# Expert rows written plainly into four places per token and summed at the end, instead of added in memory

## The edit

The four results of a token no longer share one row of an accumulator. Each (token, choice) pair has a row of its own in a DRAM tensor of 2048 rows, and an expert's results are written there without addition. The table now holds 4 x token + choice; VectorE derives the gather's row numbers from it in three more operations. Unfilled slots name a row past the end of the tensor, and both indirect transfers leave such rows out. The gather buffers are set to zero once beforehand, and the spare rows in DRAM are gone. h plus b2 stays in SBUF. At the end the four rows of each token are read back, GpSimd adds rows 2 and 3, and VectorE adds rows 0, 1 and that sum to h.

```diff
-    pair[:, :, :, 0] = (np.arange(P)[:, None] + P * np.arange(MT)[None, :])[:, :, None]
+    pair[:, :, :, 0] = TOPK * (np.arange(P)[:, None] + P * np.arange(MT)[None, :])[:, :, None] + np.arange(TOPK)
...
-    spare[:, :, :, 0] = T + np.arange(32)[:, None, None] + 32 * (np.arange(NQ) % TT)[None, :, None]
+    spare[:, :, :, 0] = TOPK * T + np.arange(32)[:, None, None] + 32 * (np.arange(NQ) % TT)[None, :, None]
...
-    acc_dram = dram("acc_dram", [(T + SPARE) * 4, QR], F32)
+    y_dram = dram("y_dram", [T * TOPK * 4, QR], F32)
...
+    y_rows_of = y_dram.rearrange("(t k c) n -> t k (c n)", k=TOPK, c=4)
+    y_back = [view(ring, slot(2 * m), TOPK, D) for m in range(MT)]
...
@@ SyncE, the end
         for m in range(MT):
-            sp.dma_start(xs[:, m, :], acc_rows[m * P:(m + 1) * P, :]).then_inc(x_tile_in[m], 16)
+            for k in range(0, TOPK, 2):
+                sp.dma_start(y_back[m][:, k:k + 2, :], y_rows_of[m * P:(m + 1) * P, k:k + 2, :]).then_inc(x_tile_in[m] if k == 0 else y_tile_in[m], 16)
@@ GpSimd
+        pool.wait_ge(pe_h, 2 * MT)
+        for n in range(2):
+            nc.gpsimd.memset(xg[n], 0.0).then_inc(xg_zeroed, 1)
...
         def gather(n, idx):
 
             for t in range(TT):
                 pool.indirect_dma_start(out=xg[n][:, t, :], out_offset=None, in_=xt_dram,
-                                        in_offset=bass.IndirectOffsetOnAxis(ap=idx[:, t:t + 1], axis=0)).then_inc(xg_in[n], 16)
-
-        def add_rows(n, idx):
+                                        in_offset=bass.IndirectOffsetOnAxis(ap=idx[:, t:t + 1], axis=0),
+                                        bounds_check=T * 4 - 1, oob_is_err=False).then_inc(xg_in[n], 16)
+
+        def put_rows(n, idx):
 
             for t in range(TT):
-                pool.indirect_dma_start(out=acc_dram, out_offset=bass.IndirectOffsetOnAxis(ap=idx[:, t:t + 1], axis=0),
-                                        in_=y_sb[n][:, t, :], in_offset=None, compute_op=ALU.add).then_inc(y_out[n], 16)
+                pool.indirect_dma_start(out=y_dram, out_offset=bass.IndirectOffsetOnAxis(ap=idx[:, t:t + 1], axis=0),
+                                        in_=y_sb[n][:, t, :], in_offset=None,
+                                        bounds_check=T * TOPK * 4 - 1, oob_is_err=False).then_inc(y_out[n], 16)
...
-        def add_expert(n, e, at, again=True):
+        def put_expert(n, e, at, stored):
 
             pool.wait_ge(y_ready, e + 2)
-            if again:
-                pool.wait_ge(y_out[1 - n], (e + n) * 24)
+            if stored is not None:
+                pool.wait_ge(y_out[n], stored)
...
@@ GpSimd, the end
-        for m in range(MT):
+        for m in range(MT + 1):
+            if m < MT:
+                pool.wait_ge(y_tile_in[m], 16)
+                nc.gpsimd.tensor_tensor(y_back[m][:, 2, :], y_back[m][:, 2, :], y_back[m][:, 3, :], ALU.add).then_inc(y_pair, 1)
+            if m == 0:
+                continue
+            m -= 1
             pool.wait_ge(sumsq_x, AT_END + m + 1)
@@ ScalarE
-        for m in range(MT):
-            act.wait_ge(b2_added, m + 1)
-            act.dma_start(acc_rows[m * P:(m + 1) * P, :], xs[:, m, :]).then_inc(acc_in, 16)
...
-            act.wait_ge(x_tile_in[m], 32)
+            act.wait_ge(h_done, 3 * m + 3)
@@ VectorE
+        def rows_of(v, x_rows, y_rows):
+            V.tensor_scalar(y_rows, v, 4.0, ct[:, K_QTR:K_QTR + 1], ALU.mult, ALU.add).then_inc(idx_xy_ready, 1)
+            dve.wait_ge(idx_xy_ready, 1)
+            st.alone(V.tensor_scalar(v, v, 0.25, -0.375, ALU.mult, ALU.add))
+            st.alone(V.tensor_scalar(v, v, ROUND, -ROUND, ALU.add, ALU.add))
+            V.tensor_scalar(x_rows, v, 4.0, ct[:, K_QTR:K_QTR + 1], ALU.mult, ALU.add).then_inc(idx_xy_ready, 1)
+
         dve.wait_ge(tab_in, 64)
-        V.tensor_scalar(idx4, tab[:, :, :, 0], 4.0, ct[:, K_QTR:K_QTR + 1], ALU.mult, ALU.add).then_inc(idx4_ready, 1)
+        rows_of(tab[:, :, :, 0], idx_x, idx_y)
...
-        for m in range(MT):
+        def whole(m):
+
+            dve.wait_ge(b2_added, MT)
+            for k in range(3):
+                dve.wait_ge(x_tile_in[m], 32)
+                if k == 2:
+                    dve.wait_ge(y_pair, m + 1)
+                V.tensor_tensor(xs[:, m, :], xs[:, m, :], y_back[m][:, k, :], ALU.add).then_inc(h_done, 1)
+                dve.wait_ge(h_done, 3 * m + k + 1)
+
+        for m in range(MT + 1):
+            if m < MT:
+                whole(m)
+            if m == 0:
+                continue
+            m -= 1
             dve.wait_ge(rstd_ready, AT_END + m + 1)
             V.scalar_tensor_tensor(xt[:, m, :], xs[:, m, :], rstd[:, m:m + 1], gain_l, ALU.mult, ALU.mult).then_inc(out_ready, 1)
```

More of the change, by code:

```diff
@@ L43 @@
 OVW = 24
-SPARE = CAP
 ROUND = 12582912.0
@@ L228, in build @@
     b1_sel = [sb(f"b1_sel{n}", 32, BF16) for n in range(2)]
-    ints = sb("ints", 192, I32)
+    ints = sb("ints", 288, I32)
     drow_i, over_i = ints[:, 0:16], ints[:, 16:16 + 2 * OVW + 1]
     drow_by = drow_i.rearrange("p (m k) -> p m k", m=MT)
-    idx4 = view(ints, 68, TT, E)
-    idx_g, idx_s = [ints[:, 164 + 3 * n:167 + 3 * n] for n in range(2)], [ints[:, 170 + 3 * n:173 + 3 * n] for n in range(2)]
-    idx_ov = ints[:, 176:179]
+    idx_x, idx_y = view(ints, 68, TT, E), view(ints, 164, TT, E)
+    idx_g, idx_s = [ints[:, 260 + 3 * n:263 + 3 * n] for n in range(2)], [ints[:, 266 + 3 * n:269 + 3 * n] for n in range(2)]
+    idx_ov = [ints[:, 272 + 3 * n:275 + 3 * n] for n in range(2)]
     tabs = sb("tabs", 2 * TT * E + 2 * TT + 2 * MT * TOPK)
@@ L241, in build @@
     gT = view(uT_sb, 0, T)
-    zeros = view(at_sb, 2 * D, D)
     waits_passed = sem("waits_passed")
-    zeros_ready, spare_zeroed = sem("zeros_ready"), sem("spare_zeroed")
+    xg_zeroed = sem("xg_zeroed")
     gains_in, wr_in, b1f_in, b1_ready, b1_selected, xt_ready, xt_stored, pe_xt, xtT_ready, pe_lg = map(sem, (
         "gains_in", "wr_in", "b1f_in", "b1_ready", "b1_selected", "xt_ready", "xt_stored", "pe_xt", "xtT_ready", "pe_lg"))
-    ex_in, ex_ready, sel_ready, pe_pos, rows_ready, table_ready, spare_in, placed, tab_in, idx4_ready = map(sem, (
-        "ex_in", "ex_ready", "sel_ready", "pe_pos", "rows_ready", "table_ready", "spare_in", "placed", "tab_in", "idx4_ready"))
-    g_all_ready, pe_gT, gT_ready, pe_b2, b2_added, acc_in = map(sem, ("g_all_ready", "pe_gT", "gT_ready", "pe_b2", "b2_added", "acc_in"))
+    ex_in, ex_ready, sel_ready, pe_pos, rows_ready, table_ready, spare_in, placed, tab_in, idx_xy_ready = map(sem, (
+        "ex_in", "ex_ready", "sel_ready", "pe_pos", "rows_ready", "table_ready", "spare_in", "placed", "tab_in", "idx_xy_ready"))
+    g_all_ready, pe_gT, gT_ready, pe_b2, b2_added = map(sem, ("g_all_ready", "pe_gT", "gT_ready", "pe_b2", "b2_added"))
     chunk_in = [sem(f"chunk_in{c}") for c in range(SLOTS)]
@@ L257, in build @@
     expert_steps = sem("expert_steps")
+    y_tile_in = [sem(f"y_tile_in{m}") for m in range(MT)]
+    y_pair, h_done = sem("y_pair"), sem("h_done")
     out_ready, out_stored = sem("out_ready"), sem("out_stored")
@@ L313, in build @@
     w_o = view(ring, slot(4), KT, D)
-    xt_dram = dram("xt_dram", [(T + SPARE) * 4, QR], F32)
-    acc_dram = dram("acc_dram", [(T + SPARE) * 4, QR], F32)
+    xt_dram = dram("xt_dram", [T * 4, QR], F32)
+    y_dram = dram("y_dram", [T * TOPK * 4, QR], F32)
     tab_dram = dram("tab_dram", [32 * NQ * E, 2], F32)
     xt_rows = xt_dram.rearrange("(t c) n -> t (c n)", c=4)
-    acc_rows = acc_dram.rearrange("(t c) n -> t (c n)", c=4)
+    y_rows_of = y_dram.rearrange("(t k c) n -> t k (c n)", k=TOPK, c=4)
+    y_back = [view(ring, slot(2 * m), TOPK, D) for m in range(MT)]
     tab_by = tab_dram.rearrange("(p q e) v -> p q e v", p=32, q=NQ)
@@ L516, in _ @@
         pool.sem_inc(pad_ready, 1)
[L518 to L521, removed]
         base = st.end()
@@ L588, in _ @@
         pool.wait_ge(xt_stored, 16 * MT)
-        pool.wait_ge(pe_h, 2 * MT)
-        pool.wait_ge(idx4_ready, 1)
+        pool.wait_ge(xg_zeroed, 2)
+        pool.wait_ge(idx_xy_ready, 2)
         def gather(n, idx):
@@ L608, in gather_expert @@
                 passed(pool)
-            nc.gpsimd.tensor_copy(idx_g[n].unsqueeze(2), idx4[:, :, bass.ds(e, 1)]).then_inc(idx_ready, 1)
+            nc.gpsimd.tensor_copy(idx_g[n].unsqueeze(2), idx_x[:, :, bass.ds(e, 1)]).then_inc(idx_ready, 1)
             pool.wait_ge(idx_ready, at)
@@ L612, in gather_expert @@
             gather(n, idx_g[n])
-        def add_expert(n, e, at, again=True):
+        def put_expert(n, e, at, stored):
             pool.wait_ge(y_ready, e + 2)
-            if again:
-                pool.wait_ge(y_out[1 - n], (e + n) * 24)
+            if stored is not None:
+                pool.wait_ge(y_out[n], stored)
             passed(pool)
-            nc.gpsimd.tensor_copy(idx_s[n].unsqueeze(2), idx4[:, :, bass.ds(e, 1)]).then_inc(idx_ready, 1)
```

(34 more changed lines are left out.)

## The computation

```
h = h + mixed @ w_out
logits = rms_norm(h, norm_ffn) @ w_router + b_router       # 512 real tokens, 32 experts
top_val, top_idx = top_k(logits, 4);  gates = softmax(top_val)
for each expert e, for its tokens:
    hid = xn[toks] @ w1[e] + b1[e]                          # 1024 -> 2048
    glu = min(hid[:, :1024], 7);  lin = clip(hid[:, 1024:], -7, 7)
    act = glu * sigmoid(1.702 * glu) * (lin + 1)
    y[toks] += gate * (act @ w2[e] + b2[e])                 # 1024 -> 1024
out = rms_norm(h + y, norm_final), without the meta tokens
```

## Where the time went without the edit

| | us |
|---|---|
| median of 3 runs | 2051.39 (2047.43 to 2053.39) |
| profiled execution, its own time | 2050.28 |
| its span | 2048.6 |
| TensorE matmul busy | 1918.3 (94%) |
| VectorE busy | 411.1 (20%) |
| ScalarE busy | 269.2 (13%) |
| GpSimd busy | 352.8 (17%) |
| first gather issued | 929.7 |
| last matmul ends | 2020.9 |

### Profiler output for the unedited kernel

The page is one execution under the profiler, slowest core; times in us unless marked ns, Lnnn a source line. Parts: engine busy times, 40 slices in busy tenths (PEclk is TensorE's granted clock), DMA queues, the critical chain, the costliest instruction groups (busy, mean ns, idle before and its releaser), DMA issues.

```text
span 2048.6 us, 37127 instructions
## 1 busy us (share of the span) xinstructions
PE 1918.3 (94%) x15825; PEld 899.2 (44%) x15825; DVE 411.1 (20%) x835; ACT 269.2 (13%) x561; POOL 352.8 (17%) x397
## 2 busy tenths in 40 slices
PE   7899999799999999946999999999999999999994
PEld 5366656344444444442344444343444444443432
DVE  2425443433320000041110101010111101010101
ACT  2202201222210000010011011111010111101101
POOL 3000000000021000033113131312222131313113
PEclk8999999899999999957999999999999999999997
DMA  3222220002032221435899999999999999999975
GB/s 114 85 62 62 62 61 13 13 13 51 8 108 81 75 73 52 172 124 218 305 405 390 407 398 408 398 407 399 406 400 402 404 399 406 398 407 398 407 296 181
DMA packets 153286, 484.97 MB, mean 237 GB/s; under 512 B 14017, under 2 KB 78625, under 8 KB 120433
## 3 DMA queue, kind: packets, MB, share of 16 engines
q1 hardware_dynamic: 101824, 434.45, 53.6%
q0 software_dynamic: 21648, 33.09, 6.9%
q10 hardware_dynamic: 29776, 16.91, 2.9%
HBM read 464.60 MB, written 19.96 MB: 237 GB/s over the span
## 4 chain that ended last, share of the span: by engine, by line
PE 92%; DVE 2%; DMA 2%; POOL 1%; issue 1%; ACT 0%; SPq 0%; POOLq 0%; DVEq 0%
PE PS L360 38%; PE PS L1431 33%; PE PS L1443 16%; PE PS L1415 1%; PE PS L1424 1%; PE PS L1408 1%; DMA ring<-in_w_in 1%; PE PS L1258 1%; PE PS L1359 1%; POOL tab_dram L582 1%; PE PS L1478 0%; DMA x_sb<-acc_dram 0%; PE PS L1384 0%; DVE at_sb L1055 0%; PE PS L1248 0%
## 5 line engine op out<-in xcount | busy, mean ns | idle before, releaser
L1431 PE MATMUL PS<-ring,mix_sb 128*32 128x512 f32 x6144 | 675.6, 595 | 0.0
L1431 PEld LDWEIGHTS PS<-ring,mix_sb 128*32 128x32 f32 x6144 | 197.3, 110 | 436.3 <-issue 430.7
L1443 PE MATMUL PS<-ring,hm_sb 128*32 128x256 f32 x6144 | 337.4, 379 | 0.9 <-ACT hm_sb L785 0.9
L360 PE MATMUL PS<-uT_sb,ring 128*128 128x512 f32 (+1 forms) x736 | 291.9, 552 | 6.8 <-DMA ring<-in_w_in 3.3
L1443 PEld LDWEIGHTS PS<-ring,hm_sb 128*32 128x32 f32 x6144 | 199.6, 110 | 146.0 <-issue 18.5
L1162 DVE TENSOR_SCALAR hm_sb<-PS 128x768 f32<-128x768 f32 x32 | 30.6, 958 | 928.3 <-PE PS L1431 928.3
L360 PEld LDWEIGHTS PS<-uT_sb,ring 128*128 128x128 f32 x736 | 137.4, 205 | 156.8 <-issue 156.8
L601 POOL DMA_INDIRECT acc_dram<-hm_sb,ints x96 | 151.8, 1581 | 47.3 <-POOL ints L620 23.9
L360 PE MATMUL PS<-ring 128*128 128x129 f32 (+4 forms) x592 | 146.3, 378 | 12.2 <-DVE ring L986 5.4
L620 POOL COPY ints<-ints 128x3 int32 (+1 forms) x32 | 5.9, 185 | 737.0 <-ACT hm_sb L796 737.0
L360 PEld LDWEIGHTS PS<-ring 128*128 128x128 f32 (+1 forms) x592 | 82.9, 193 | 72.8 <-issue 50.2
(11 more groups left out here) (247 smaller groups left out, 1140.8 us busy)
## 6 DMA issues: line engine op xcount, KB each, us to landing
ring<-in_w SPq DMA_DIRECT2D x384, 1024.0 KB, 9.5
ring<-in_w_in SPq DMA_DIRECT2D x8, 1024.0 KB, 5.4
ring<-in_w_in ACTq DMA_DIRECT2D x14, 512.0 KB, 3.9
ring<-in_w_in SPq DMA_DIRECT2D x10, 512.0 KB, 5.2
ring<-m_dram POOLq DMA_DIRECT2D x16, 256.0 KB, 4.5
ring<-in_w_out SPq DMA_DIRECT2D x1, 4096.0 KB, 15.9
ring<-in_w_m_proj ACTq DMA_DIRECT2D x7, 512.0 KB, 3.7
ring<-in_w_a_proj ACTq DMA_DIRECT2D x7, 512.0 KB, 3.7
```

What stands on the lines that cost most here:

```text
L360: last = nc.tensor.matmul(out, w, r, start=n == 0, stop=n == len(pairs) - 1)
L1431: last = nc.tensor.matmul(PS[32 * j:32 * j + 32, t, :].rearrange("p (c n) -> p c n", c=2), xgT[n][:, k, 32 * t:32 * t + 32], w1_c[k][:, :, ...
L1443: last = nc.tensor.matmul(PS[32 * j:32 * j + 32, 3 + t, 0:QR], actT[:, k, 32 * t:32 * t + 32], w2_c[k // 2][:, k % 2, j * QR:(j + 1) * QR] ...
```

## Expected

The prediction took TensorE, never idle, to bound the expert loop, and the end to decide the change: 0.6 - 2.5 + 18 + 3.3 - 5.5, about +14 us, giving 2065.5 us, range 2058 to 2072.

## On the chip

New time over old: 1.0106, so slower.

The kernel takes 2071.56 us (median of 4 runs, 2068.61 to 2075.27), against 2049.69 us (median of 4, 2047.43 to 2053.39) for the kernel before. The ratio is 1.0106, with a 95% interval of 1.0082 to 1.0129: slower by about 22 us. The profiled execution took 2075.27 us with a span of 2073.5 us, the slowest of its four; the one shown of before took 2050.28 us with a span of 2048.6 us. So the two traces differ by 24.9 us, 3 us more than the medians.

A forecast was written before the change was run, and what follows sets the result against it.

The forecast's parts named there:

- The loop keeps its period: Expert loop: TensorE is never idle and nothing on the chain waits for gathers or row writes, so its period stays.
- The rival: Expert loop: busy DMA engines hold TensorE back; fewer rows save 0.7 us per step, about 2043 us; chance of faster 0.05.
- The three operations ahead of the loop: Before the expert loop: three small VectorE operations join the path to the first gather, some 0.6 us more.
- The cheaper last write: Last expert's end: plain writes save about 3 x 0.6 us on GpSimd and perhaps 1 us of landing, together some 2.5 us.
- The longer read: Read back at the end: 8.4 MB instead of 2.1 MB at 401 GB/s, 22.5 us with latency, about 18 us more.
- The first three tiles' sums hide under the read: End: only the last tile's pair sum (2.0 us) and third addition (1.3 us) add time; earlier tiles' sums run under the read.
- The sum: End: 18 us longer read, plus 3.3 us last tile's sums, less 5.5 us for three normalisation rounds now under the read.

## Afterwards

### Why the prediction was right in its direction and range, and short by a third in its size

**The main cause.** The kernel is slower because the work of combining a token's four results moved from beside the expert loop to a tail in which TensorE is idle. From the issue of the read back to the last normalised tile it takes 35.1 us in place of 13.0 us. Two things fill that time in parallel: 8.4 MB come in instead of 2.1 MB, and VectorE and GpSimd make sixteen additions of 128 x 1024 (twelve and four) that no engine made before. The tail, from the last expert result to the end, grew from 27.7 to 48.3 us. Cutting the read to a quarter shortened it by 3.4 us, leaving out twelve of the sixteen additions by 6.2 us, and both together by 17.8 of the 20.6 us that the change had added (that kernel took 2056.49 us, +4.9 us to the kernel before). Neither of the two alone is the cause.

**The loop keeps its period: right.** The forecast was that fewer and plain row writes change nothing in a loop that waits for none of them. TensorE is busy 428.00 of 428.00 us in the loop in both traces, in the same pieces of 10.44 and 10.36 us, though DMA traffic fell from 401 to 394 GB/s and GpSimd's load by a fifth (105 to 84 us). The rival, that full DMA engines hold TensorE back unseen and fewer rows would give some 20 us, does not hold here: from the first gather to the last result the experts took 1089.2 us for 1091.3 us, and in four variants of the changed kernel they took 0.7 to 2.1 us less than before.

**The three operations ahead of the loop: right.** VectorE derives the gather's row numbers in three more operations. From the first write of the experts' table to the first gather it takes 27.3 to 27.4 us in five kernels with the change (it and four variants), and 26.5 us in two without it (the kernel before and its variant with plain writes): 0.9 us, where 0.6 us were forecast.

**The cheaper last write: right in the sum in the trace, by luck in its parts, and not seen in the time.** It was put at 2.5 us, from three cheaper instructions (0.6 us each) and 1 us of landing; the stretch from the last result to the read back shrank by 2.8 us (9.9 to 7.1 us). But the landing counts from the start of the third write, so only two of the three instructions stand ahead of it: up to that start 1.1 us were saved, and the landing took 1.7 us less (3.84 to 2.11 us). With plain writes alone in the kernel before, which leaves out the sum over a token's experts, it shrank by 2.6 us, but the time was unchanged (ratio 0.9999, 0.9989 to 1.0009).

**The longer read: right in its length, in part by luck.** The last tile was forecast 22.5 us after the read begins, at the loop's 401 GB/s and with 1.5 us of latency, an estimate that no row gave. It was there by 22.5 us (issue 2032.33 us, its pair sum starts at 2054.88 us), and by 23.4 us in the kernel that makes only one addition per tile. In the kernel after the change the read ran at 393 to 444 GB/s, 423 on average, from the tenth slice to the twenty-fifth, of 40 slices of the time from 2025 to 2070 us. The first of these begins 2.8 us after the read's issue:

```profile
GB/s 15 7 0 124 91 1 0 146 335 415 393 444 415 422 422 437 422 430 422 430 430 422 430 415 422 233 408 36 0 0 0 0 339 127 0 0 167 299 226 240
```

The Trainium skill, "DMA: Bandwidth & Descriptors", section "Where 436 GB/s comes from", puts the ceiling of the ports at 435 GB/s; the slices of this read stand close to it. The same section says that for a transfer between HBM and SBUF the HBM side, about 358 GB/s, is the limit; this read ran above that, and the measurement decides. By the measured 423 GB/s the 8.4 MB take 19.8 us and not 21, and 2.7 us are left for start and landing, where the forecast had 1.5 us; the two made up for each other.

**The first three tiles' sums hide under the read: wrong, and this is the step that failed.** The forecast counted VectorE additions at their 1.3 us, one of them after the last tile's arrival, and took the earlier tiles as done by then. Ahead of the last tile VectorE had nine additions and two normalising operations to do. At 1.23 and 1.28 us these are 13.6 us; begun when the first tile was there, 5.1 us after the read's issue, they would have ended 3.8 us before the last tile's arrival. They took 9.2 us more. Two additions and one normalising operation lasted 3.3 us each beside a pair sum of GpSimd, which is some 6 us, and VectorE stood idle for 3.0 us, 2.4 of them waiting for the first pair sum. So it began the last tile 27.9 us after the issue, 5.4 us after that tile had arrived. With all sums moved to VectorE each addition took 1.22 us again, the last tile was begun 22.6 us after the issue and the tail was 3.7 us shorter, though VectorE then had four additions more. The pair sum itself was put at 2.0 us and took 2.5 us on average.

The Trainium skill, "SBUF — State Buffer", section "Who interferes with whom", says that a VectorE instruction with two inputs in SBUF contends with a GpSimd instruction that reads SBUF, and that the ports they share are locked by one of them, not divided. The trace agrees: a pair sum on GpSimd ran from 2049.95 to 2052.28 us, and a normalising operation that began on VectorE at 2050.08 us ended at 2053.37 us, 1.1 us after it, where it takes 1.28 us alone. By that rule a pair sum on GpSimd can't run beside VectorE's additions.

**The sum.** For the piece from the issue of the read to the last normalised tile the forecast had 18 + 3.3 - 5.5 = 15.8 us; 22.1 us were measured. After the last tile's arrival it has 12.6 us: 5.4 us until VectorE begins, 3.8 us for three additions and 3.4 us to the end of the last normalisation. The forecast had 3.3 us for the pair sum and one addition, and about 3 us for the rest. These 6.3 us are most of the 8 us by which +14 us fell short of +22 us.

**What stays open.** The last 1.4 us: from the end of VectorE's last operation to the end of the span it takes 4.7 us in the kernel before and 6.1 to 6.5 us in all six other kernels (the changed one, its four variants, and the kernel before with the plain write alone). Why was not found. It is one trace of each kernel, and the 1.4 us are a part of the 20.6 us by which the tail grew. The start of the expert stage is no cost that can be put on the change: the first table write started at 903.4, 904.9, 905.8, 906.9 and 908.5 us in five kernels with the same code up to there, and at 903.2 and 904.4 us in the two without the change. TensorE's granted clock had short dips in the token mixing at other places in each trace (0.91 at 140 to 160 us after the change and 1.00 there before). Whether a part of those 0 to 5 us is systematic can't be told from one trace of each kernel.

### What to carry to other kernels

Adding in memory costs GpSimd more (1.58 for 1.00 us per transfer) and lands later (3.84 for 2.11 us), but beside a loop that TensorE fills it is free; work that it spares the tail is not. Before sums are moved into a tail, lay the engine's whole queue against the arrival of the data, tile by tile, and not only the last tile's work. Before splitting elementwise work with two SBUF inputs between VectorE and GpSimd, look for stretched operations: here VectorE was busy for 26.0 us with a quarter of the additions on GpSimd and for 24.7 us with all of them itself.

### What the runs showed of the hardware that was not expected

Beside a pair sum on GpSimd, operations of 1.23 and 1.28 us on VectorE lasted 3.3 us, and a pair sum that GpSimd began while a VectorE addition was under way lasted 3.07 us in place of 2.33 us. An indirect write with the bounds test and with a third of all slots left out (2048 rows written for 3072 slots) costs GpSimd as much (1.00 us) as a plain one that writes all 96 rows (0.98 us). The last one lands in 2.11 us for 2.42 us.
